# Seven block products in place of eight for the gate and up matmuls of an expert layer

### What is the reference?

```python
aff = jax.nn.softmax((t @ w_router).astype(jnp.float32), axis=-1)
gate, idx = lax.top_k(aff.T, cap)                       # cap = 128
xe = t[idx]                                             # 16 x 128 x 1024
hid = jax.nn.silu(jnp.einsum('ecd,edf->ecf', xe, w_gate)) * jnp.einsum('ecd,edf->ecf', xe, w_up)
ye = jnp.einsum('ecf,efd->ecd', hid, w_down) * gate[..., None].astype(t.dtype)
return jnp.zeros_like(t).at[idx.reshape(-1)].add(ye.reshape(-1, t.shape[-1]))
```

### What does the change do?

Gate and up are computed together, by seven products of blocks where there were eight. The 128 gathered tokens are cut into two halves of 64, the 1024 inputs and the 1024 outputs into two halves of 512. Each product is 64 tokens x 512 inputs x 512 outputs, for gate (PSUM partitions 0 to 63, the left column half of the array) and for up (partitions 64 to 127, the right column half), with matmuls of the two alternating. The products' operands are blocks, or sums and differences of blocks. VectorE makes the sums of weight blocks (eight operations of 128x2048 elements per expert), those of the tokens, and the sums of the products. ScalarE moves products out of PSUM, takes silu, and moves the up part from the upper partitions to the lower. TensorE's order for expert i is: product 1, product 2, transpose of the hidden rows of i-1, down(i-1), transpose of the rows of i+1, products 3 to 7. The first halves of the gate and up weights of expert i+1 are loaded after product 3 of expert i, the second halves after product 6. One buffer holds the gathered rows where there were two. All 16 experts are written out, without a loop on any engine. Some buffers lie elsewhere in SBUF.

```diff
@@ -1812,20 +1811,31 @@
     nc, A, ps = e.nc, e.arena, e.ps
     names = ("gate", "up", "down")
     W, s_w = e.W, e.s_we
-    xe = A.take("xe", 2, D)
+    TG, TU = (A.take(f"w_sums_{n}", 3, 4, 512, high=True) for n in ("gate", "up"))
+    xe = A.take("xe", D)
     xT = A.take("xT", 2, KD, P)
-    sg = A.take("sg", FF)
-    hid = A.take("hid", FF)
+    SA = A.take("x_sums", 3, 4, 64)
+    C = A.take("products", 3, 512)
+    um = A.take("up_moved", 512)
+    y = A.take("y", D)
     hT = A.take("hidT", KD, P)
-    y = A.take("y", D)
-    gcol = A.take("gcol", 1)
-    e.x_out, e.s_xout = A.take("x", TL, D, high=True), [e.keep_sem(f"bt_xin{i}") for i in range(TL)]
+    hid = e.rows[:, 0]
...
+    B = {n: {"11": W[n][:, 0, :, 0:512], "12": W[n][:, 0, :, 512:], "21": W[n][:, 1, :, 0:512], "22": W[n][:, 1, :, 512:]} for n in names[0:2]}
+    T = {"gate": TG, "up": TU}
+    c12, c21, c22 = C[:, 0], C[:, 1], C[:, 2]
+    lo, hi = slice(0, 64), slice(64, 128)
+    a11, a12, a21, a22 = (lambda i, k0=k0, r=r: xT[:, i % 2, k0:k0 + 4, r] for k0, r in ((0, lo), (4, lo), (0, hi), (4, hi)))
+    S1, S2, S4 = (SA[:, j] for j in range(3))
+    X, Y, Z, V = range(4)

...
+            for i in range(NE):
+                if i:
+                    for half in range(2):
+                        sp.wait_ge(s_d, 2 * (i - 1) + half + 1)
+                        load("down", i, half)
+                if i + 1 < NE:
+                    sp.wait_ge(s_p, 7 * i + 3)
+                    load("gate", i + 1, 0)
+                    load("up", i + 1, 0)
+                    sp.wait_ge(s_t4, 2 * i + 2)
+                    sp.wait_ge(s_p, 7 * i + 6)
+                    load("gate", i + 1, 1)
+                    load("up", i + 1, 1)
...
+            def pair(bank, left, right, first, last):
+                for k in range(4):
+                    nc.tensor.matmul(ps[lo, bank, :], left[:, k], right["gate"][:, k], start=first and k == 0, stop=last and k == 3, skip_group_check=not first)
+                    ins = nc.tensor.matmul(ps[hi, bank, :], left[:, k], right["up"][:, k], start=first and k == 0, stop=last and k == 3, skip_group_check=not first)
+                ins.then_inc(s_p, 1)
+
+            def block_of(b):
+                return {n: B[n][b] for n in names[0:2]}
+
+            def sum_of(j):
+                return {n: T[n][:, j] for n in names[0:2]}

...
+            def hidden_turned(i):
+                pe.wait_ge(s_m11, i + 1)
+                pe.wait_ge(s_m12, i + 1)
+                pe.wait_ge(s_m22, i + 1)
+                pe.wait_ge(s_m21, i + 1)
+                turn(hid, s_ht)
+
+            def down(i):
...
+            pe.wait_ge(s_xe, 16)
+            turn(xe, s_xt)
+            for i in range(NE):
                 pe.wait_ge(s_xT, i + 1)
-                if not first:
-                    pe.wait_ge(s_sg, i)
-                half("gate", 0, x, i, 0)
-                if not first:
-                    pe.wait_ge(s_hid, i)
-                    turn(hid, s_ht)
-                half("gate", 0, x, i, 1)
-                if not first:
-                    down(i - 1, second)
-                if not last:
-                    pe.wait_ge(s_xe[1 - b], 16 * rounds)
-                    turn(xe[:, 1 - b], s_xt)
-                for h in range(2):
-                    half("up", 2, x, i, h)
-
-            pe.wait_ge(s_xe[0], 16)
-            turn(xe[:, 0], s_xt)
-            body(0, 0, True, False, rounds=1)
-            body(1, 1, False, False, second=True, rounds=2)
-            with pe.Fori(1, NE // 2 - 1) as j:
-                body(2 * j, 0, False, False, rounds=j + 1)
-                body(2 * j + 1, 1, False, False, rounds=j + 2)
-            body(NE - 2, 0, False, False, rounds=NE // 2)
-            body(NE - 1, 1, False, True)
-            pe.wait_ge(s_hid, NE)
-            turn(hid, s_ht)
-            down(NE - 1, False)
+                for n in names[0:2]:
+                    pe.wait_ge(s_w[n][0], 16 * (i + 1))
+                if i:
+                    pe.wait_ge(s_g11, i)
+                pair(X, a11(i), block_of("11"), True, True)
+                pe.wait_ge(s_sa, 4 * i + 1)
+                pe.wait_ge(s_t1, 2 * i + 2)
+                if i:
+                    pe.wait_ge(s_c12, i)
+                pair(Z, S1, sum_of(0), True, True)
+                if i:
+                    hidden_turned(i - 1)
+                    down(i - 1)
+                if i + 1 < NE:
+                    pe.wait_ge(s_xe, 16 * (i + 2))
+                    turn(xe, s_xt)
+                pe.wait_ge(s_sa, 4 * i + 4)
+                pe.wait_ge(s_t3, 2 * i + 2)
+                if i:
+                    pe.wait_ge(s_c21, i)
+                pair(V, a21(i), block_of("12"), True, True)
+                pe.wait_ge(s_t2, 2 * i + 2)
+                if i:
+                    pe.wait_ge(s_u1, i)
+                pair(Y, S2, sum_of(1), True, True)
+                for n in names[0:2]:
+                    pe.wait_ge(s_w[n][1], 16 * (i + 1))
+                pe.wait_ge(s_k1, i + 1)
+                pair(X, a12(i), block_of("21"), False, True)
+                pe.wait_ge(s_k5, i + 1)
+                pair(Z, S4, block_of("22"), False, True)
+                pe.wait_ge(s_t4, 2 * i + 2)
+                pe.wait_ge(s_u2, i + 1)
+                pair(V, a22(i), sum_of(2), True, True)
+            hidden_turned(NE - 1)
+            down(NE - 1)

...
+            def opened(out, gate, up, signal):
+                nc.scalar.activation(out, gate, ACT.Silu)
+                nc.scalar.activation(um[lo], up, ACT.Copy).then_inc(signal, 1)
+
+            rows_in(0)
+            for i in range(NE):
+                if i:
+                    act.wait_ge(s_c21, i)
+                    nc.scalar.activation(hid[hi, 0:512], c21[lo], ACT.Silu).then_inc(s_g21, 1)
+                act.wait_ge(s_p, 7 * i + 1)
+                if i:
+                    act.wait_ge(s_m12, i)
+                nc.scalar.activation(c12, ps[:, X, :], ACT.Copy).then_inc(s_k1, 1)
+                act.wait_ge(s_p, 7 * i + 2)
+                if i:
+                    act.wait_ge(s_m22, i)
+                nc.scalar.activation(c22, ps[:, Z, :], ACT.Copy).then_inc(s_k5, 1)
+                if i:
+                    act.wait_ge(s_ht, i)
+                    if i >= 2:
+                        act.wait_ge(s_d, 2 * (i - 1))
+                    nc.scalar.activation(hT, ps[:, 6:8, :].rearrange("p a (b c) -> p (a b) c", c=P), ACT.Copy).then_inc(s_hT, 1)
+                if i + 1 < NE:
+                    rows_in(i + 1)
+                act.wait_ge(s_p, 7 * i + 5)
+                opened(hid[lo, 0:512], ps[lo, X, :], ps[hi, X, :], s_g11)
+                act.wait_ge(s_c22, i + 1)
+                nc.scalar.activation(hid[hi, 512:], c22[lo], ACT.Silu).then_inc(s_g22, 1)
+                act.wait_ge(s_c12, i + 1)
+                act.wait_ge(s_m11, i + 1)
+                opened(hid[lo, 512:], c12[lo], c12[hi], s_g12)
...
+            TT = nc.vector.tensor_tensor
+
+            def first_sums(i):
+                for n in names[0:2]:
+                    dve.wait_ge(s_w[n][0], 16 * (i + 1))
+                    if i:
+                        dve.wait_ge(s_p, 7 * (i - 1) + 2)
+                    TT(T[n][:, 0], B[n]["12"], B[n]["11"], ALU.subtract).then_inc(s_t1, 1)
+
+            def token_sums(i):
+                dve.wait_ge(s_xT, i + 1)
+                if i:
+                    dve.wait_ge(s_p, 7 * (i - 1) + 6)
+                TT(S1, a21(i), a22(i), ALU.add).then_inc(s_sa, 1)
+                dve.wait_ge(s_sa, 4 * i + 1)
+                TT(S2, S1, a11(i), ALU.subtract).then_inc(s_sa, 1)
+                dve.wait_ge(s_sa, 4 * i + 2)
+                TT(S4, a12(i), S2, ALU.subtract).then_inc(s_sa, 1)
+                TT(a21(i), a11(i), a21(i), ALU.subtract).then_inc(s_sa, 1)
+
+            def last_corner(i):
+                dve.wait_ge(s_p, 7 * i + 7)
+                TT(c21, c21, ps[:, V, :], ALU.add).then_inc(s_c21, 1)
+                dve.wait_ge(s_g21, i + 1)
+                TT(hid[hi, 0:512], hid[hi, 0:512], c21[hi], ALU.mult).then_inc(s_m21, 1)
+
+            def output(i):
                 dve.wait_ge(s_d, 2 * i + 2)
-                if not first:
+                if i:
                     dve.wait_ge(s_out, 16 * i)
-                nc.vector.scalar_tensor_tensor(out=y, in0=ps[:, 4:6, :].rearrange("p a b -> p (a b)"), scalar=gcol, in1=e.rows[:, 3],
+                nc.vector.scalar_tensor_tensor(out=y, in0=ps[:, 4:6, :].rearrange("p a b -> p (a b)"), scalar=e.gateT[:, i:i + 1], in1=e.rows[:, 3],
                                                op0=ALU.mult, op1=ALU.mult).then_inc(s_y, 1)
-            hidden(0, True)
-            output(0, True)
-            with dve.Fori(1, NE) as i:
-                hidden(i, False)
-                output(i, False)
-    A.give(*("w_" + n for n in names), "xe", "xT", "sg", "hid", "hidT", "y", "gcol", "idxT", "gateT")
+
+            first_sums(0)
```

(136 more changed lines are left out.)

### Where does the old version spend its time?

One profiled execution on the slowest core, in us unless ns is written; L12 is line 12 of the kernel. 1 busy time (PEld: TensorE's weight loads), 2 busy tenths in 40 slices (PEclk: granted clock), 3 DMA queues, 4 the chain that ended last, 5 costly groups with the idle time before them and its releaser, 6 DMA issues. The chain is left out here.

```text
span 3650.5 us, 33089 instructions
## 1 busy us (share of the span) xinstructions
PE 3421.9 (94%) x12596; PEld 1779.6 (49%) x12596; DVE 1589.7 (44%) x2885; ACT 754.4 (21%) x1464; POOL 620.5 (17%) x488
## 2 busy tenths in 40 slices
PE   7999999987996799999989989999899999999999
PEld 3546655546943344444434554345444444444444
DVE  4727844765445100000008668899462322222510
ACT  3015633433421000000003222233411100011000
POOL 0004410026600000000002120144320321221000
PEclk9999999988997899999999999999999999999999
DMA  7400000044344688888843032222312111110400
GB/s 260 161 23 1 1 13 24 24 115 111 87 146 181 242 316 322 318 319 310 314 160 138 24 69 90 62 63 70 130 52 98 41 35 46 46 47 18 155 23 35
DMA packets 203810, 428.05 MB, mean 117 GB/s; under 512 B 72985, under 2 KB 131513, under 8 KB 190977
## 3 DMA queue, kind: packets, MB, share of 16 engines
q1 hardware_dynamic: 194242, 394.65, 31.2%
q0 software_dynamic: 8272, 29.38, 2.7%
q10 hardware_dynamic: 1152, 2.10, 0.2%
HBM read 381.02 MB, written 43.88 MB: 116 GB/s over the span
## 5 line engine op out<-in xcount | busy, mean ns | idle before, releaser
L1901 PE MATMUL psum<-arena 128*128 128x512 f32 x1536 | 667.6, 593 | 3.2 <-DVE arena L1984 1.3
L3509 PE MATMUL psum<-arena 128*128 128x512 f32 x1232 | 534.1, 597 | 4.3 <-DVE arena L3576 3.3
L1901 PEld LDWEIGHTS psum<-arena 128*128 128x128 f32 x1536 | 288.9, 190 | 359.3 <-issue 356.2
L3509 PEld LDWEIGHTS psum<-arena 128*128 128x128 f32 x1232 | 236.1, 192 | 301.7 <-issue 296.2
L3673 PE MATMUL psum<-arena 128*128 128x512 f32 x512 | 222.9, 598 | 3.4 <-DMA arena<-in_w_ffn_down_dram 3.4
L775 PE MATMUL psum<-arena 128*128 128x512 f32 (+1 forms) x512 | 200.0, 545 | 1.1 <-PEq L485 1.1
L2957 PE MATMUL psum<-arena 128*128 128x512 f32 x400 | 183.8, 603 | 3.5 <-ACT arena L3019 3.2
L2457 DVE TENSOR_SCALAR_CACHE_REDUCE arena<-arena 128x1024 f32<-128x1024 f32 (+2 forms) x192 | 173.6, 942 | 2.7 <-PEq L2530 0.8
L3047 POOL TENSOR_SCALAR arena<-arena 128x128 f32<-128x128 f32 (+7 forms) x64 | 112.9, 1776 | 329.6 <-DVE arena L3083 329.6
L3587 DVE TENSOR_TENSOR arena<-arena,psum 128x512 f32<-128x512 f32 x44 | 30.3, 689 | 306.9 <-PE psum L3509 306.9
L3673 PEld LDWEIGHTS psum<-arena 128*128 128x128 f32 x512 | 98.0, 192 | 128.3 <-issue 123.8
(11 more groups left out here) (549 smaller groups left out, 4856.6 us busy)
## 6 DMA issues: line engine op xcount, KB each, us to landing
arena<-in_w_gate_dram SPq DMA_DIRECT2D x32, 2048.0 KB, 7.3
arena<-in_w_up_dram SPq DMA_DIRECT2D x32, 2048.0 KB, 9.2
arena<-in_w_down_dram SPq DMA_DIRECT2D x32, 2048.0 KB, 8.2
arena<-in_w_mod_dram SPq DMA_DIRECT2D x11, 2048.0 KB, 8.1
arena<-gd_rows SPq DMA_DIRECT2D x56, 256.0 KB, 4.0
arena<-in_w_in_dram SPq DMA_DIRECT2D x22, 512.0 KB, 4.3
arena<-in_w_ffn_gate_dram SPq DMA_DIRECT2D x11, 1024.0 KB, 5.4
arena<-in_w_ffn_up_dram SPq DMA_DIRECT2D x11, 1024.0 KB, 5.4
```

What stands on the lines that cost most here:

```text
L1901: ins = nc.tensor.matmul(ps[:, banks + j, :], lhs[:, k], W[n][:, h, k % 4, j * 512:(j + 1) * 512], start=(k == 0), stop=(k == KD - 1))
L3509: ins = nc.tensor.matmul(out(q), left[:, k], right[:, k], start=first and k == 0, stop=last and k == 3, skip_group_check=not first)
```

### How long did it take before?

| | |
|---|---|
| time, median of 3 runs | 3648.37 us (3646.48 to 3650.99) |
| profiled execution, its span | 3650.5 us |
| TensorE busy, share of the span | 3421.9 us, 94% |
| VectorE busy, share of the span | 1589.7 us, 44% |
| the expert stage's matmuls (line 1901), busy | 667.6 us of TensorE |
| TensorE idle before them | 3.2 us in all |
| loads of gate, up and down weights, 2048 KB each, issue to landing | 7.3, 9.2 and 8.2 us |

### What happened to the run time?

Slower: a run takes 1.0% more time than it did.

The changed kernel takes 3682.72 us (median of 4 runs, 3678.93 to 3690.45) against 3647.45 us: 1.0102 times the time before, interval 1.0087 to 1.0116. It is slower by 35.3 us. The profiled execution has a span of 3688.6 us.

What follows compares the result with a forecast made beforehand. TensorE was taken to bound the expert stage. A gain of 3.5 less 2.8 us of waits left 0.7 us per expert, 11 us; with 5 us for start and tail, 3648 - 11 + 5 = 3642 us, range 3617 to 3692.

Steps and rivals of the forecast that it cites:

- The strongest way to the other side: Expert weight loads: a coarser schedule leaves DMA engines idle, then late, 3 us more per expert, 3690 us; slower had 0.37.
- Pairs of half-width matmuls run side by side: Gate and up products on TensorE: two column halves run nearly side by side, 56 pairs at 0.4333 us each.
- 3.5 us gained per expert by that: Gate and up matmuls on TensorE: 24.3 us in place of 27.7 us, 55 us gained in 16 experts.
- The transposed hidden rows, copied with no matmul to cover it, cost 1.3 us: Between transpose and down: the copy out of PSUM has no matmul beside it and costs 1.3 us per expert.
- Product 2 waits 0.8 us for VectorE's sums: Next expert's product 2: two weight sums start only after product 6 and end about when wanted, 0.8 us.
- The first-half loads land near product 1's start, 0.7 us: Gate and up loads after product 3, behind down's: 4.2 MB take 13 us, put at 0.7 us per expert.
- The clock: TensorE in the expert stage: taken at the full clock, with no term for a fall.
- Start and end of the stage, 5 us for the first expert's sums and the last one's tail: Expert stage's two ends: the first expert waits for its sums and the last for its tail, 5 us together.
- The prediction's other way to 3690 us, code that no longer loops: Instruction fetch: unlooped code is fetched behind 2 MB transfers, then 3690 us; slower as a whole had chance 0.37.

### Why was the prediction wrong?

The prediction was 3642 us, 0.2% faster; measured were 3682.7 us, 1.0% slower. The direction was wrong, and the range (3617 to 3692 us) held the time only because it was wide enough for both signs. The strongest way to the other side that it named, loads that leave the DMA engines idle and then come late, 3 us more per expert and 3690 us in all, is what happened: an expert took 45.2 us where its sum had 42.4.

**Main cause.** The changed kernel uses the first halves of the gate and up weights until product 3, which stands behind down. Only then are both given free at once, 13.3 us before TensorE wants the next ones, and 4 MB took 15.6 us to land (up, in the expert looked at). TensorE waited 15 times, 39.9 us in all. When block 11 of both matrices (the first 512 inputs and outputs, the only block that product 1 reads) was loaded as soon as product 1 and the first sum were done, some 24 us ahead of the rest of the half, with all work and all bytes the same, this wait fell to 1.5 us, an expert went from 45.20 to 42.09 us and the kernel to 3648.1 us, 1.0002 times the time before (0.9993 to 1.0012). So this one moment, with the clock that fell behind the waits, is worth the whole loss: what the kernel took more than the kernel before went from 35.3 to 0.5 us.

The sum over 14 experts, between the transposes of the first and the fifteenth expert's hidden rows (602.74 us before, 632.75 us after, 30.0 us more):

| | us |
|---|---|
| TensorE's work at full clock: 565.75 (run with the early block) less 602.74 | -37.0 |
| half clock: TensorE busy 577.87 us less 565.75, the same 2242 records | +12.1 |
| waits for the up weights, 14 | +39.3 |
| waits for the transposed hidden rows, 14 of 1.11 | +15.6 |
| sum | +30.0 |

The start of the stage adds 9.6 us and its end 1.5 us, which makes the stage 41.1 us longer (763.2 against 722.1 us).

Point by point:

- *Pairs of half-width matmuls run side by side*: right. They start together, a pair per 0.43 us.
- *3.5 us gained per expert by that*: it was 37.0 / 14 = 2.64 us. The pairs and down pass as the sum had them; about 0.8 us per expert are latencies of the matmuls and transposes at the waits, which the rows count as busy. This share is what remains when 56 pairs and 32 records at 0.4333 us and 1.46 us of transposes are taken from TensorE's 40.41 us in an expert, and wasn't isolated.
- *The transposed hidden rows, copied with no matmul to cover it, cost 1.3 us*: 1.11 us, right.
- *Product 2 waits 0.8 us for VectorE's sums*: hidden behind the load in the changed kernel; 0.56 us where the load no longer came late.
- *The first-half loads land near product 1's start, 0.7 us*: this is the step that failed. It measured 39.3 / 14 = 2.8 us. The sum had 13 us for 4.2 MB at the stage's mean rate, which just fits the 13.3 us that are there, and named the down load, the scatter and the gather without pricing them; the loads took 15.6 us. A rate over the whole stage says little of a burst: the engines moved 0 GB/s in one stretch of an expert and 431 in another. How much of the 2.6 us more is the scatter's wasn't isolated. 14 times 2.1 us are 29.5 us of the miss.
- *The clock*: put at nothing, without a reason. In 7 of 14 experts the granted clock halved with or right after such a wait, 12.1 us in all. With block 11 loaded early it stayed at 1.00 in these 14 experts, so it came with the waits.
- *Start and end of the stage, 5 us for the first expert's sums and the last one's tail*: 11.1 us, and in the main by something else. TensorE waited 10.8 us for the second expert's rows, which one buffer in place of two made it ask for only after the first transpose, behind most of the small parameters of a later stage. They landed after 20.3 us, where the kernel before, which asked ahead of these, had them after 5.4 us. Transposing those rows later gained nothing (3684.2 us); with the small parameters behind all expert loads, on top of the early block, the kernel was 7.6 us faster (3640.5 us). The 1.5 us at the end stay unexplained.

Two rivals fell. That the order of the queue is to blame: with the second half of down behind gate and up the kernel took 3668.7 us, and 27.6 us of waiting stayed. That there are too many bytes for the time: without any down loads after the first expert it took 3672.1 us and waited 25.8 us. Both shorten the wait by about 1 us per expert, and with it most of the time at half clock. The prediction's other way to 3690 us, code that no longer loops, cost nothing that can be seen: no wait of TensorE in the stage is put down to its sequencer, and the kernel with the early block, as long and without loops too, takes the time of the kernel before.

### What carries over to other kernels?

When a change makes compute shorter and moves a buffer's last use to a later step, write down for each load the time from the moment its buffer is free to the moment its data are wanted, and compare that with a landing time that counts what else is in flight in that stretch; the mean rate of the stage hides it. Splitting a load by when its parts fall free can pay for this: here it took away 96% of the wait, without a byte or a buffer more. Waits of 2 to 4 us on TensorE can cost more than their length: here 39.3 us of them brought 12.1 us of half clock. And a buffer taken away delays not only the use of the data but the request, and what the request then queues behind.

### What did the runs show of the hardware?

- The granted clock fell to half after waits as short as 1.96 us (a wait ended at 1828.17, the clock was at half from 1829.1 on) and did not after others of 3.04 us (ended at 1557.86). In the changed kernel's 14 experts, 7 of 14 such waits came with a fall.
- Taking a third of the weight bytes away brought the up load's landing only from 15.6 to 14.4 us in the experts looked at; the down weights left out had been moved mostly before that load was asked for.
- The gathered rows of the second expert (128 rows of 4 KB) took 20.3 us to land when asked for behind the small parameters log_dt and B_re, with the DMA engines at 0 GB/s for some 12 us of it, 5.4 us when asked for just ahead of them, and 4.4 us when all small parameters were moved away.
- GpSimd took 3.38 us to issue the scatter of an expert's output in the changed kernel and 1.59 us before. It took 3.38 us in the kernel with block 11 loaded early too, so this is not what the time was lost by.
